# Latent projections of a tile moved beside the tile's own chunk attention

## The edit

ORDER is rearranged. In window w, `steps` now gives the L, T, N, R, S, U and W sums of tile w itself, and the K, Q and V sums of tile w + 1 as before (the norm of tile w + 2, where it is made here, also stays in its window). Window -1 is left with K, Q, V and the norm, and window 7 receives tile 7's latent sums, spread over the first 30 of its 40 items. The stores, the loads of rope factors and h, and the mask loads follow their new places.

```diff
-ORDER = (("L0", 8), ("L1", 8), ("L2", 8), ("K0", 8), ("TQ", 2), ("K1", 8), ("TV", 1), ("x0", 0), ("K2", 8), ("cq", 0), ("x2", 0),
-         ("N0", 2), ("ck", 0), ("K3", 8), ("x4", 0), ("N1", 2), ("Q0", 8), ("x6", 0), ("N2", 2), ("L3", 8), ("N3", 2), ("V0", 8),
-         ("R0", 2), ("TN", 8), ("Q1", 8), ("S0", 2), ("V1", 8), ("n0", 0), ("U0", 1), ("U1", 1), ("V2", 8), ("n2", 0), ("R1", 2), ("S1", 2),
-         ("V3", 8), ("n4", 0), ("U2", 1), ("W0", 1), ("Q2", 8), ("n6", 0), ("U3", 1), ("W1", 1), ("Q3", 8), ("W2", 1), ("W3", 1))
+ORDER = (("L0", 8), ("L1", 8), ("L2", 8), ("K0", 8), ("TQ", 2), ("K1", 8), ("TV", 1), ("L3", 8), ("cq", 0), ("K2", 8), ("N0", 2),
+         ("ck", 0), ("K3", 8), ("N1", 2), ("Q0", 8), ("N2", 2), ("V0", 8), ("N3", 2), ("x0", 0), ("Q1", 8), ("R0", 2), ("x2", 0),
+         ("V1", 8), ("S0", 2), ("x4", 0), ("U0", 1), ("U1", 1), ("V2", 8), ("x6", 0), ("R1", 2), ("S1", 2), ("Q2", 8), ("U2", 1),
+         ("W0", 1), ("TN", 8), ("V3", 8), ("n0", 0), ("U3", 1), ("W1", 1), ("n2", 0), ("Q3", 8), ("n4", 0), ("W2", 1), ("W3", 1), ("n6", 0))
...
-def steps(t):
-
-    return [s for s in ORDER if t + 1 in OWN_NORM or s[0][0] not in "xn" and s[0] != "TN"]
+def steps(w):
+
+    own = [(w, n, u) for n, u in ORDER if w >= 0 and n[0] not in "KQVxn" and n != "TN"]
+    after = [(w + 1, n, u) for n, u in ORDER if w + 1 < NT and (n[0] in "KQV" or w + 2 in OWN_NORM and (n[0] in "xn" or n == "TN"))]
+    place = {n: i for i, (n, _) in enumerate(ORDER)}
+    return sorted(own + after, key=lambda s: place[s[1]])
...
+def places(w):
+
+    items = ca0(w + 1) - ca0(w)
+
+    n = 30 if w + 1 == NT else items
+    total = sum(units for _, _, units in steps(w))
+    at = [[] for _ in range(items)]
...
+                    e.wait_ge(SM["pj_full"], SUM_NO[t, "L3"] + 1)
+                    e.wait_ge(SM["st_h20"], 16 * (10 + min(u, 2)))
+                    for s in range(1, 4):
+                        e.wait_ge(SM["st_h2%d" % s], 16 * 10)
+                    e.dma_start(out=((hTo if (u + 1) % 2 else hT)[:, :]), in_=h2D[u + 1]).then_inc(SM["h2_in%d" % ((u + 1) % 2)], 16)
...
-                if w >= 0:
-                    store_o(w, 2)
+                if t + 1 < NT:
+                    store_o(t, 2)
...
                 for p in range(ca0(w + 1) - ca0(w)):
+                    if w == NT - 1 and p == 31:
+
+                        e.wait_ge(SM["pj_full"], len(SUMS))
+                        for hh in range(2):
+                            for b in range(2):
+                                e.dma_start(out=KC[b][hh][96:100, :], in_=maskr[0]).then_inc(SM["mask_in"], 16)
+                            e.dma_start(out=QC[0][hh][96:100, :], in_=maskr[1]).then_inc(SM["mask_in"], 16)
...
+                    elif name == "K0":
+                        e.wait_ge(SM["wck_in"], 16)
                         if t == 0 or t in OWN_NORM:
                             e.wait_ge(SM["hT_set"], norm_done(t))
                         else:
                             e.wait_ge(SM["h2_in%d" % (t % 2)], 16 * (t // 2))
-                    elif name == "K0":
-                        e.wait_ge(SM["wck_in"], 16)
...
-                        if sums:
-                            for step in sums[p]:
-                                project(w + 1, *step)
+                        for step in sums[p]:
+                            project(*step)
```

More of the change, by code:

```diff
@@ L82, in now @@
         return self.n[name]
-ORDER = (("L0", 8), ("L1", 8), ("L2", 8), ("K0", 8), ("TQ", 2), ("K1", 8), ("TV", 1), ("x0", 0), ("K2", 8), ("cq", 0), ("x2", 0),
[3 rows of a table removed]
+ORDER = (("L0", 8), ("L1", 8), ("L2", 8), ("K0", 8), ("TQ", 2), ("K1", 8), ("TV", 1), ("L3", 8), ("cq", 0), ("K2", 8), ("N0", 2),
[3 rows of a table added]
 ON_ACT = "KQT"
 OWN_NORM = (1, NT - 1)
-def steps(t):
-    return [s for s in ORDER if t + 1 in OWN_NORM or s[0][0] not in "xn" and s[0] != "TN"]
-SUMS = [(t, n) for t in range(NT) for n, units in steps(t) if units]
+def steps(w):
[3 more added lines that the diff above has]
+    return sorted(own + after, key=lambda s: place[s[1]])
+SUMS = [(t, n) for w in range(-1, NT) for t, n, units in steps(w) if units]
 SUM_NO = {s: i for i, s in enumerate(SUMS)}
@@ L123 @@
 ITEMS = [(t, n) for t in range(NT) for n in range(8 * n_banks(t))]
[L126 to L130, removed]
+def places(w):
[3 more added lines that the diff above has]
+    at = [[] for _ in range(items)]
     u = 0
-    for name, units in steps(t):
+    for t, name, units in steps(w):
         if not units:
-            at[max(u - 1, 0) * n // total].append((name, 0, 0, True))
+            at[max(u - 1, 0) * n // total].append((t, name, 0, 0, True))
         for p in range(n):
@@ L137, in places @@
             if mine:
-                at[p].append((name, mine[0], mine[-1] + 1, mine[-1] + 1 == units))
+                at[p].append((t, name, mine[0], mine[-1] + 1, mine[-1] + 1 == units))
         u += units
@@ L408, in sum_bank @@
             return PS[5 + SUM_NO[t, name] % 3]
-        def sums_before(t):
-            return sum(s[0] < t for s in SUMS)
         def ca_parts(t, b):
@@ L560, in ready @@
                 e.wait_ge(SM[s], v)
-            for w in range(-1, NT - 1):
-                t = w + 1
+            for w in range(-1, NT):
+                t, u = w, w + 1
                 cols = slice(t * 512, (t + 1) * 512)
@@ L566, in sync_program @@
                     e.wait_ge(SM["qp_set"], 2 * t)
[L567 to L572, removed]
-                    for k in range(8):
[L574 to L583, removed]
-                if w >= 0:
-                    store_o(w, 0)
+                if t >= 0:
+                    for q in range(4):
+                        e.dma_start(out=cosT[32 * q:32 * q + 32, :], in_=ropeD[t][:, 0:512]).then_inc(SM["rope_in"], 16)
+                        e.dma_start(out=sinT[32 * q:32 * q + 32, :], in_=ropeD[t][:, 512:1024]).then_inc(SM["rope_in"], 16)
@@ new lines, in sync_program @@
+                if t > 0:
+                    store_o(t - 1, 3)
+                if u in OWN_NORM or u == 0:
+                    e.wait_ge(SM["hT_set"], norm_done(u))
+                if u + 1 in OWN_NORM:
+                    for k in range(8):
+                        load_x(xb(0, k), x1T, u + 1, k)
+                elif u + 1 < NT:
+                    e.wait_ge(SM["pj_full"], SUM_NO[t, "L3"] + 1)
[3 more added lines that the diff above has]
+                    e.dma_start(out=((hTo if (u + 1) % 2 else hT)[:, :]), in_=h2D[u + 1]).then_inc(SM["h2_in%d" % ((u + 1) % 2)], 16)
@@ L586, in sync_program @@
+                if u in OWN_NORM or u == 0:
+                    e.dma_start(out=h2D[u], in_=(hTo if u % 2 else hT)[:, :]).then_inc(SM["st_h20"], 16)
+                if t < 0:
+                    continue
+                store_o(t, 0)
                 ready(t, "N3")
@@ L589, in sync_program @@
                 e.dma_start(out=kpD[:, cols], in_=kps[0:32, :]).then_inc(SM["st_pj"], 16)
-                if w >= 0:
-                    store_o(w, 1)
+                store_o(t, 1)
                 e.wait_ge(SM["qp_set"], 2 * t + 2)
@@ L602, in sync_program @@
                                 in_=vs[:, :].rearrange("p (s i c) -> p i s c", i=4, c=192)[:, i2]).then_inc(SM["st_pj"], 16)
-            store_o(NT - 2, 3)
             e.wait_ge(SM["st_pj"], 144 * NT)
             e.wait_ge(SM["st_h20"], 16 * 13)
-            for s in range(1, 4):
-                e.wait_ge(SM["st_h2%d" % s], 16 * 10)
             e.wait_ge(SM["pj_full"], len(SUMS))
@@ L623, in sync_program @@
                 e.dma_start(out=h2[t][:, :], in_=h2D[t]).then_inc(SM["h2_in%d" % t], 16)
-            for i in range(4):
+            for i in range(2, 4):
                 store_o(NT - 1, i)
@@ L791, in gpsimd_program @@
             for w in range(-1, NT):
-                sums = places(w + 1) if w + 1 < NT else None
+                sums = places(w)
                 if w >= 0:
                     cast(NMU + w)
[L795 to L801, removed]
-                for p in range(ca0(w + 1) - ca0(w)):
+                for p in range(ca0(w + 1) - ca0(w)):
+                    if w == NT - 1 and p == 31:
[4 more added lines that the diff above has]
+                            e.dma_start(out=QC[0][hh][96:100, :], in_=maskr[1]).then_inc(SM["mask_in"], 16)
                     N = ca0(w) + p + 2
@@ L806, in gpsimd_program @@
                         e.memset(pbC[N % 6][0:64, :].rearrange("p (a c) -> p a c", c=256)[:, :, 192:256], 0.0).then_inc(SM["cz_set"], 1)
-                    if sums:
[L808 to L812, removed]
+                    for t, name, _, _, ends in sums[p]:
+                        if ends and name in ("L0", "L1", "L2"):
+                            square_sum_rows(t, int(name[1]))
+                        elif ends and name in ("L3", "S0", "S1"):
+                            rotate_sum(t, name)
             e.wait_ge(SM["cpv_full"], ca0(NT))
@@ L1059, in scores @@
```

(10 more changed lines are left out.)

## What the kernel has to compute

```python
h = modulate(rmsnorm(x, mix_norm[l]), sh2, sc2)
z = h @ w_in[l]
q_lat, kv_lat, k_pe_raw, ca_q, ca_k, ca_v, gate_a, gate_b = jnp.split(z, splits, axis=-1)
y_a = mla_attention(q_lat, kv_lat, k_pe_raw, ...) @ w_branch_a[l]   # rmsnorm of the latents, up-projection, rope, causal softmax
y_b = chunk_attention(ca_q, ca_k, ca_v, rel_bias[l]) @ w_branch_b[l]   # each chunk of 64 sees itself and 8 chunks to its left
merged = jax.nn.sigmoid(gate_a) * y_a + jax.nn.sigmoid(gate_b) * y_b
x = x + g2[:, None, :] * (merged @ w_out[l])
```

## Baseline

| | before |
|---|---|
| median time | 3405.01 us (3 runs, 3397.77 to 3406.72) |
| profiled execution, its own time | 3397.82 us |
| profiled execution, its span | 3396.3 us |
| cores' spans | 3369.0 to 3396.3 us, granted TensorE clock 0.993 to 0.995 |
| TensorE (PE) busy | 3193.6 us, 94% of the span |
| VectorE (DVE) busy | 1530.8 us, 45% |
| ScalarE (ACT) busy | 1542.5 us, 45% |
| chain that ended last | PE 84%, DMA 6%, DVE 3%, ACT 3%, issue 2% |

### One profiled run, no edit

The page is one execution under the profiler, slowest core; times in us unless marked ns, Lnnn a source line. Parts: engine busy times, 40 slices in busy tenths (PEclk is TensorE's granted clock), DMA queues, the critical chain, the costliest instruction groups (busy, mean ns, idle before and its releaser), DMA issues.

```text
span 3396.3 us, 47981 instructions; the slowest of 8 cores (3369.0 to 3396.3 us)
## 1 busy us (share of the span) xinstructions
PE 3193.6 (94%) x15426; PEld 1464.9 (43%) x15426; DVE 1530.8 (45%) x2018; ACT 1542.5 (45%) x2207; POOL 165.4 (5%) x308
## 2 busy tenths in 40 slices
PE   0999999999998898879999999999999999999998
PEld 0344444444443455444444443444444444444443
DVE  2422444444435777664544545555523333333332
ACT  1311234234334676778888889322323322332231
POOL 0000000000001111110000000000000000000000
PEclk9999999999999999999999999999999999999999
DMA  9454343453335333456424241676541011101100
GB/s 228 107 102 140 115 109 83 129 134 80 113 114 159 90 99 89 113 131 209 127 82 123 69 139 35 205 238 206 155 162 50 13 38 50 50 10 41 50 25 26
DMA packets 153380, 359.73 MB, mean 106 GB/s; under 512 B 33329, under 2 KB 57137, under 8 KB 142898
## 3 DMA queue, kind: packets, MB, share of 16 engines
q1 hardware_dynamic: 139890, 274.33, 25.5%
q0 software_dynamic: 13248, 82.32, 10.9%
HBM read 302.84 MB, written 132.65 MB: 128 GB/s over the span
## 4 chain that ended last, share of the span: by engine, by line
PE 84%; DMA 6%; DVE 3%; ACT 3%; issue 2%; SPq 0%; POOL 0%; DVEq 0%; ACTq 0%; POOLq 0%
PE ps L877 20%; PE pss L892 15%; PE pss L877 10%; PE pss L992 6%; PE pss L1069 6%; PE ps L1084 6%; PE ps L842 5%; PE pss L842 4%; PE ps L912 3%; PE ps L1102 3%; PE pss L929 2%; ACT pM L1387 2%; PE pss L912 1%; PE ps L1008 1%; DMA x<-xT 1%
## 5 line engine op out<-in xcount | busy, mean ns | idle before, releaser
L877 PE MATMUL ps<-hT,w 128*128 128x512 bf16 x3360 | 745.5, 379 | 1.1 <-DVE actT L1523 1.1
L1387 ACT ACTIVATE pM<-pss 128x1024 bf16<-128x1024 f32 x576 | 532.1, 951 | 81.0 <-PE pss L1069 58.6
L892 PE MATMUL pss<-actT,w 128*128 128x512 bf16 x2464 | 536.2, 379 | 0.0
L877 PEld LDWEIGHTS ps<-hT,w 128*128 128x128 bf16 x3360 | 328.3, 98 | 398.1 <-issue 1.6
L892 PEld LDWEIGHTS pss<-actT,w 128*128 128x128 bf16 x2464 | 240.9, 98 | 290.0
L877 PE MATMUL pss<-hT,w 128*128 128x512 bf16 x1568 | 356.1, 381 | 5.3 <-DVE actT L1523 4.3
L1265 ACT ACTIVATE sg<-ps 128x512 f32<-128x512 f32 x210 | 125.4, 597 | 500.6 <-PE ps L877 479.0
L1523 DVE TENSOR_TENSOR actT<-sg,ps 128x512 bf16<-128x512 f32 x210 | 144.2, 687 | 439.4 <-PE ps L877 419.4
L1084 PE MATMUL ps<-pM,vp 128*128 128x512 bf16 (+3 forms) x1152 | 324.0, 362 | 13.6 <-DVE oAs L1718 10.0
L1069 PE MATMUL pss<-qc,kc 96*128 96x512 bf16 (+4 forms) x1152 | 325.1, 364 | 10.5 <-ACT pM L1387 6.9
L1712 DVE RECIPROCAL rA<-ps 64x512 f32<-64x512 f32 x64 | 214.7, 3354 | 176.2 <-PE ps L1084 175.3
(11 more groups left out here) (154 smaller groups left out, 3353.3 us busy)
## 6 DMA issues: line engine op xcount, KB each, us to landing
wbf<-wsrc POOLq DMA_DIRECT2D x23, 1024.0 KB, 9.7
xa<-x1T SPq DMA_DIRECT2D x88, 256.0 KB, 4.4
xb<-adaw SPq DMA_DIRECT2D x32, 512.0 KB, 4.9
gaD<-gst POOLq DMA_DIRECT2D x64, 256.0 KB, 2.5
gA<-gaD SPq DMA_DIRECT2D x64, 256.0 KB, 5.7
x2T<-xa SPq DMA_DIRECT2D x64, 256.0 KB, 2.7
aw<-adaw SPq DMA_DIRECT2D x12, 1024.0 KB, 18.5
w<-wsrc POOLq DMA_DIRECT2D x11, 1024.0 KB, 23.3
```

What stands on the lines that cost most here:

```text
L877: i = e.matmul(ps[:, :], lhsT=W1[:, w0 + k * 256 + 128 * half:w0 + k * 256 + 128 * half + 128], rhs=hTk(k), start=k == 0, stop=k == 7)
L892: i = e.matmul(PS[4 + m % 2][:, :], lhsT=W2[:, m * FF + j * 128:m * FF + (j + 1) * 128], rhs=act(j), start=j == 0, stop=j == JF - 1)
L1387: e.activation(out=pM[x % 3][:, 0:cols], in_=SS[x % 2][:, 0:cols], func=AF.Exp, scale=SCALE_MLA).then_inc(SM["p_set"], 1)
```

## A guess before measuring

TensorE was taken as nearly always busy in the streaming part, so only the two ends could move: +20 us at the back and -13 at the front gave +7, so 3412 us, range 3394 to 3430.

## On the chip

The kernel now needs 1.0% more time.

The changed kernel takes 3432.07 us (median of five runs) against 3405.01: 1.0102 times the kernel before, with a 95% interval of 1.006 to 1.0143. Of these five, one in which the clock of one die was disturbed (3798.78 us) is left out of the ratio, and of the four that count three took 3423.28 to 3432.07 us and one, whose cores ran at a granted clock between 0.977 and 0.988, took 3473.51. The profiled execution took 3423.28 us (3397.82 before). In it TensorE's busy time rose by 7.1 us and the span by 25.4, so most of the time lost is time in which TensorE waited.

The account below looks back on a forecast made before the run.

Parts of the forecast that it names:

- +20 us at the end: Hand-over from last chunk attention to latent attention: first weighted sum comes about 20 us later, relative to the window's start.
- The gain at the front: Stretch before tile 0's chunk attention: 59 matmuls (12.9 us) leave, waits about cancel, gain of 13 us.
- The length of the chain: Value stores, reloads, first weighted sum after the last projection: 34 us instead of 38.8, as competing casts would be over.
- place 30 of 40, about 24 to 26 us later: Window 7: the last projection stands at this place, so the store and reload chain starts 24 to 26 us later.
- TensorE has room for them: Window 7: the 59 matmuls moved beside tile 7's attention fit on TensorE, as almost no projections remain there.
- A rival that fell short: Follow-up theory, all windows: the rearranged sequence itself costs, with clock dips; 3425 us or more expected; no chance given.

## Afterwards

### Why the prediction was wrong

It forecast 3412 us in a range of 3394 to 3430, as a sum of +20 us at the end and -13 at the front, with a change within 0.3% and a slower kernel about equally likely. The kernel took 3432.07 us, 1.02% more (0.6 to 1.43%). The direction of the sum was right; its size was not. By the stages of the traces the stretch from the first projection to the first latent weighted sum grew by 30.5 us (487.3 to 517.8) instead of 7.

**The main cause.** The latent sums of the last tile were moved from before its chunk attention to beside it (into window 7, the stretch of tile 7's chunk attention), and the latent attention can only begin when their results have gone to HBM and come back. In the kernel before, the last of these stores was issued just as tile 6's attention ended (0.0 us), and the 37 us of stores and reloads (38.8 on the slowest core) ran almost wholly under tile 7's attention. In the changed kernel it was issued 42.2 us after that point. So the first latent weighted sum moved from 4.8 to 28.4 us after the end of the last chunk attention, and that attention itself grew from 30.9 to 48.6 us. Against these 41.3 us stand 13.8 us gained at the front. With tile 7's sums alone put back ahead of its attention, and the front left as changed, the gap was 6.3 us and the attention 31.5: the cost at the end is due to that move, as shown by this run. It took back only 16.9 of the 30.5 us, because the sums then lengthened tile 6's attention (below).

**The gain at the front: right.** Forecast were 13 us, for 59 matmuls that leave it (at 19.81 us for 91 matmuls they are 12.8, not 12.9, which changes nothing), with the waits there about as long as before; measured were 43.1 to 29.3 us, 13.8, and the matmuls in the front fell from 163 to 104.

**The length of the chain: nearly right.** From the first value store to the first weighted sum it was taken as 34 us instead of 38.8, because other transfers at the start of the window would be over. On the slowest core it was 38.2 us, and by medians over the cores 36.6 us against 37.4 before; the shortening hardly came.

**The step that failed: the last projection at "place 30 of 40, about 24 to 26 us later".** The prediction took the old pace of window 7 (40 items in 30.9 us) and let the 59 matmuls fit in, since "TensorE has room for them". The last value store came 42.2 us later. That is about 17 of the 21 us by which the sum at the end was too low (+41.3 us instead of +20); the chain, which hardly became shorter, is the other 4. TensorE's busy time in the window rose by 12.9 us, as forecast, but the sums bring more than matmuls: VectorE's work there rose from 18.9 to 38.2 us, and the sums hang together in a short chain (latents, squares, norm, scaled latents, queries), behind which the later work of an engine waits, because each engine's program has a fixed order. TensorE stood 5.2 us for the scaled latents alone. In all other windows the chunk sums of the next tile stand between the links of that chain; in window 7 there are none. How much of the 17 us is due to this chain is not shown: taking its longest wait away gained 1.3 us.

**What sets the pace of window 7 stays open.** Moving eight casts from VectorE to ScalarE brought the last value store 1.6 us forward, empty room ahead of the first query sum, in which the chain can finish, 1.3 us, both together 2.8 us. Each removed the work or wait it aimed at, and other waits took the place. Pressing the sums into the first 12 of the 40 places, with two stores of attention output moved behind the reload, brought the store 13.2 us forward and the first latent weighted sum 7.3, while the attention stayed as long (48.1 us); the kernel was then 0.63% slower than before (0.43 to 0.83%), which the whole time does not separate from 1.02%.

**A rival that fell short.** That the rearranged sequence costs in every window is true only in small: from the first weighted chunk sum to the end of tile 5's attention 352.6 us became 354.8.

**More than the hand-over.** With tile 7's sums back ahead of its own attention, they stood beside tile 6's, which took 79.1 us instead of 55.6, so the stretch from the first projection to the first latent weighted sum still took 13.6 us more than before (500.9 against 487.3). The 59 matmuls of one tile's latent sums had cost about 14 us in the front, where they stood among the chunk projections and had no attention beside them; gathered in one place beside chunk attention, with their evictions and norms, they cost 18 to 24. Part of the 24 may be due to the place this run gave them, behind all others in one window; this was not separated.

### What to carry to other kernels

Room on one engine is not room for a chain: before work is moved beside other work, count what it asks of every engine and which of its links will have nothing to hide under when the work between them stays behind. For the last tile, ask first what waits for its results; here a store and reload of nearly 40 us had hidden under the last attention and showed as a wait of 1.5 us only. The Trainium skill's advice to issue a DMA early, compute, and wait late ("DMA: Bandwidth & Descriptors", section "Rules for kernel authors") applies to the store before a reload too; the traces here agree, with a gap of 4.8 us behind early stores and 28.4 behind late ones.

### What was not expected of the hardware

**Two engines that slow each other.** VectorE's two products that make the scaled latents (cqn) took 1.41 us together in the windows of before and 2.42 in the changed kernel, with the same shapes. In the changed order GpSimd's sum for kps, the rotated part of the latent keys, falls on them, and takes longer too (median over all cores and windows 1.26 us before, 1.69 after). VectorE and then GpSimd of the kernel before, on core 1 (start us, us, engine, line, work):

```profile
1197.03 1.41 DVE L1614 SCALAR_TENSOR_TENSOR cqn<-latr,vec,rs 128x512 bf16<-128x512 f32 x2
```

```profile
1210.18 1.25 POOL L786 TENSOR_TENSOR kps<-rtA,rtB 32x512 bf16<-32x512 f32 x1 [5.24 <-ACT pbC L1348]
```

and of the changed kernel:

```profile
1188.48 2.42 DVE L1615 SCALAR_TENSOR_TENSOR cqn<-latr,vec,rs 128x512 bf16<-128x512 f32 x2
```

```profile
1188.65 1.69 POOL L788 TENSOR_TENSOR kps<-rtA,rtB 32x512 bf16<-32x512 f32 x1 [0.72 <-DVE rtB L1600]
```

The Trainium skill ("SBUF — State Buffer", section "SBUF: two separate sides") says that a VectorE instruction with two SBUF inputs and a GpSimd instruction that reads SBUF exclude each other for its whole length. These rows agree: both are such, and both grew where they met (1.41 to 2.42 and 1.25 to 1.69 us). The attention of tiles 2 to 4 grew from 57.0 to 57.3 us to 58.3 to 58.4; whether this 1 us is the reason was not tried. In tile 7's window VectorE's products for the chunk attention itself (pbC) met GpSimd's squares of the latents (sql). Three such products of the kernel before, and three of the changed kernel with the square that fell on them:

```profile
1480.88 1.90 DVE L1664 TENSOR_TENSOR pbC<-te,e 128x512 bf16<-128x512 f32 x3 [0.52 <-ACT te L1344]
```

```profile
1473.42 2.74 DVE L1665 TENSOR_TENSOR pbC<-te,e 128x512 bf16<-128x512 f32 x3
```

```profile
1473.53 1.48 POOL L779 TENSOR_TENSOR sql<-latr 128x512 bf16<-128x512 f32 x1 [0.75 <-DVE latr L1631]
```

Four of the 21 products of that window took 0.97 to 1.53 us instead of 0.69, each beside such a square or a sum of GpSimd's for the rotated queries, and all 21 took 16.9 us instead of 13.4. So part of what the moved sums cost VectorE fell on work that was there before.

**The clock where TensorE stood.** In the gap between the last chunk attention and the latent attention the granted clock was 0.50, the level of 1.2 GHz; TensorE had done nearly nothing before it came back at that level. The changed kernel on core 1 (stretch, length, busy time of PE, PEld, DVE, ACT and POOL with instructions, granted clock, DMA share, GB/s):

```profile
1515.69:1535.50 19.81, 0.03 (x1) 0.06 (x2) 0.69 (x1) 0.00 (x0) 0.41 (x1) 0.50 0.95 182
1535.50:1545.90 10.40, 2.23 (x7) 0.57 (x8) 0.00 (x0) 2.32 (x3) 0.00 (x0) 0.50 1.01 320
1545.90:1565.00 19.10, 17.75 (x71) 6.55 (x72) 4.92 (x3) 15.21 (x17) 0.00 (x0) 0.86 1.03 296
```

The kernel before, on core 1, entered the latent attention at 0.50 too:

```profile
1506.26:1510.00 3.74, 1.23 (x5) 0.47 (x6) 0.69 (x1) 1.18 (x2) 0.40 (x1) 0.50 1.00 355
1510.40:1530.00 19.60, 18.33 (x75) 6.76 (x74) 5.25 (x3) 16.15 (x18) 0.00 (x0) 0.87 1.03 255
```

So the low clock at the entry cost the latent attention nothing extra beside the kernel before: from its first to its last weighted sum it took 607.1 us before and 607.2 after.
